# GpSimd takes four low parts at one norm, two at another, and two tiles of the last result

**Profile.** The page is one execution under the profiler, slowest core; times in us unless marked ns, Lnnn a source line. Parts: engine busy times, 40 slices in busy tenths (PEclk is TensorE's granted clock), DMA queues, the critical chain, the costliest instruction groups (busy, mean ns, idle before and its releaser), DMA issues.

```text
span 1708.0 us, 27390 instructions
## 1 busy us (share of the span) xinstructions
PE 1668.6 (98%) x10625; PEld 1602.8 (94%) x10625; DVE 1184.0 (69%) x2276; ACT 664.9 (39%) x1055; POOL 1132.4 (66%) x677
## 2 busy tenths in 40 slices
PE   8999999999999999999999999999999999999997
PEld 3899878797999999999999999999999999999996
DVE  4340334645778789899888888446887888888745
ACT  2545222433334333343433443335444444444432
POOL 1677321132335889887677667778989799989952
PEclk9999999999999999999999999999999999999999
DMA  8555212134214889989999999979999999999951
GB/s 278 206 164 158 77 63 80 45 132 148 75 63 127 293 273 317 337 266 327 353 358 351 360 353 361 337 301 358 405 391 399 371 407 402 402 409 398 400 194 65
DMA packets 192706, 461.27 MB, mean 270 GB/s; under 512 B 21185, under 2 KB 99009, under 8 KB 192449
## 3 DMA queue, kind: packets, MB, share of 16 engines
q1 hardware_dynamic: 79872, 242.31, 39.9%
q0 software_dynamic: 46080, 167.79, 26.3%
q10 hardware_dynamic: 66624, 49.42, 8.7%
HBM read 407.64 MB, written 51.83 MB: 269 GB/s over the span
## 4 chain that ended last, share of the span: by engine, by line
PE 90%; DVE 6%; POOL 2%; issue 1%; DMA 1%; ACT 1%; SPq 0%; DVEq 0%; POOLq 0%
PE ps L936 58%; PE ps L699 18%; PE ps L947 5%; PE ps L719 2%; PE ps L728 1%; POOL tLo L655 1%; POOL ug L665 1%; PE ps L909 1%; DMA raw<-in_w 1%; PE ps L840 1%; PE ps L862 0%; PE ps L850 0%; PE ps L794 0%; POOL mLo L649 0%; DVE hLo L1322 0%
## 5 line engine op out<-in xcount | busy, mean ns | idle before, releaser
L655 POOL TENSOR_TENSOR tLo<-tab,tHi 128x1024 fp32r<-128x1024 f32 x256 | 624.9, 2442 | 144.8 <-ACT tHi L1187 141.8
L1187 ACT CAST tHi<-tab 128x1024 fp32r<-128x1024 f32 x256 | 267.9, 1046 | 288.1 <-PE ps L936 263.9
L936 PE MATMUL ps<-hHi,tLo 128*128 128x384 f32 x1024 | 346.6, 339 | 4.0 <-POOL tLo L655 3.3
L936 PE MATMUL ps<-actHi,tLo 128*128 128x384 f32 x1024 | 342.3, 334 | 1.6 <-POOL tLo L655 1.6
L936 PE MATMUL ps<-hHi,tHi 128*128 128x384 f32 x1024 | 342.2, 334 | 0.0
L936 PE MATMUL ps<-hLo,tHi 128*128 128x384 f32 x1024 | 342.2, 334 | 0.0
L936 PE MATMUL ps<-actLo,tHi 128*128 128x384 f32 x1024 | 342.1, 334 | 0.0
L936 PE MATMUL ps<-actHi,tHi 128*128 128x384 f32 x1024 | 342.0, 334 | 0.0
L643 POOL TENSOR_TENSOR wLo<-raw,wHi 128x1024 fp32r<-128x1024 f32 x53 | 128.3, 2421 | 290.2 <-ACT wHi L1019 290.2
L1588 DVE SCALAR_TENSOR_TENSOR ug<-ug,ps 128x1024 f32<-128x1024 f32 x160 | 190.3, 1217 | 52.4 <-DMA ug<-in_urows,eidx 47.6
L1598 DVE SCALAR_TENSOR_TENSOR ps<-ug,act_s,ps 128x1024 f32<-128x1024 f32 x158 | 202.6, 1282 | 5.4 <-DVE ps L1598 0.5
(11 more groups left out here) (357 smaller groups left out, 2488.7 us busy)
## 6 DMA issues: line engine op xcount, KB each, us to landing
tab<-in_tab SPq DMA_DIRECT2D x256, 512.0 KB, 6.6
raw<-in_w SPq DMA_DIRECT2D x101, 512.0 KB, 4.2
gate_scratch<-stage ACTq DMA_DIRECT2D x48, 512.0 KB, 6.6
gt<-gate_scratch SPq DMA_DIRECT2D x32, 768.0 KB, 6.5
gelu_scratch<-ga ACTq DMA_DIRECT2D x112, 192.0 KB, 5.8
gin<-gelu_scratch SPq DMA_DIRECT2D x112, 192.0 KB, 9.0
ug<-in_urows,eidx POOLq DMA_INDIRECT x160, 6.9
ug<-in_vrows,eidx POOLq DMA_INDIRECT x160, 7.5
```

The lines of the kernel that those rows point to most:

```text
L655: pool.tensor_tensor(tLo[:, n % SPL], tab[:, n % TABS], tHi[:, n % SPL].bitcast(F32), ALU.subtract).then_inc(s_tlo, 1)
L936: last = mm(ps[:, bank, 0:TD], w, x[:, k, 0:TD], start=first, stop=end)
L1187: nc.scalar.copy(tHi[:, n % SPL], tab[:, n % TABS]).then_inc(s_thi, 1)
```

**Timings so far.**

| what | value |
|---|---|
| measured median (3 runs) | 1709.5 us (1708.32 to 1712.36) |
| profiled execution, span | 1708.0 us |
| PE busy | 1668.6 us (98%) |
| DVE busy | 1184.0 us (69%) |
| ACT busy | 664.9 us (39%) |
| POOL busy | 1132.4 us (66%) |
| chain that ended last | PE 90%, DVE 6%, POOL 2% |

**Computes.**

```python
h = rmsnorm(x, g_mix) * (1 + sc1) + sh1
z = h @ w_in                          # conv and mLSTM mixer follow
y = concatenate([group_rmsnorm(y_conv, 8, g_conv), group_rmsnorm(hm, 4, g_mlstm)], -1) @ w_out
x = x + gt1 * y
h = rmsnorm(x, g_ffn) * (1 + sc2) + sh2
x = x + gt2 * peer(h, w_pq, sub_keys, u_tab, v_tab)
return rmsnorm(x, g_final)
```

**Change tried.** Low parts 1, 3, 5 and 7 at the mixer's norm and 3 and 6 at the second norm are made by GpSimd, the latter in two instructions (add the shift, then subtract the high part) where VectorE used one. GpSimd also makes tiles 3 and 7 of y: it multiplies them by the gain before the inverse RMS is ready, and by the inverse RMS after. TensorE and the stores wait on GpSimd's semaphores for these tiles. The diff, without the new semaphores' declarations:

```diff
@@ -100,6 +100,15 @@
 SQUARES_AT = {124: (0, 1), 125: (2, 3), 126: (4,)}
 N_LASTGATE = G_FIRST + (NSTEP - 1) * G_SPAN // NSTEP
 N_YT = NCH + 121
+Y_POOL = (3, 7)
+LO_POOL = ((), (1, 3, 5, 7), (3, 6))
+
+
+def lo_by_vector(made, k):
+    before = sum(KT - len(LO_POOL[m]) for m in range(made))
+    return before + k + 1 - sum(j < k for j in LO_POOL[made])
+
+
 S_YX = 122
 
 
@@ -594,7 +608,10 @@
                     if c % 4 == 3 and c // 4 + 1 < NCH // 4:
                         gates_back(c // 4 + 1)
             for k in range(KT):
-                sp.wait_ge(s_yo, k + 1)
+                if k in Y_POOL:
+                    sp.wait_ge(s_yp, Y_POOL.index(k) + 1)
+                else:
+                    sp.wait_ge(s_yo, k + 1 - sum(j < k for j in Y_POOL))
                 sp.dma_start(o["y"][:, k], yo[:, k]).then_inc(s_out, 16)
             sp.wait_ge(s_out, 16 * (10 + KT))
 
@@ -634,8 +651,26 @@
                                     pattern=[[-NL, NB], [0, NL]], channel_multiplier=1))
             pool.affine_select(out=smask[:], in_=smask[:], compare_op=ALU.is_ge, fill=0.0, base=0,
                                pattern=[[1, TS]], channel_multiplier=-1).then_inc(s_const, 1)
+            def mixer_lo(k):
+
+                pool.wait_ge(s_hhi, KT + k + 1)
+                pool.tensor_tensor(hLo[:, k, 0:T], (xc if k < CT else zq)[:, k % 4], hHi[:, k, 0:T].bitcast(F32), ALU.subtract).then_inc(s_hlp, 1)
+
+            def second_lo(k):
+
+                pool.wait_ge(s_hhi, 2 * KT + k + 1)
+                pool.tensor_scalar(hLo[:, k, 0:TP], hf[:, k, 0:TP], mod[:, 3 * KT + k, 0:1], None, ALU.add).then_inc(s_hls, 1)
+                pool.wait_ge(s_hls, LO_POOL[2].index(k) + 1)
+                pool.tensor_tensor(hLo[:, k, 0:TP], hLo[:, k, 0:TP], hHi[:, k, 0:TP].bitcast(F32), ALU.subtract).then_inc(s_hlp, 1)
+
             for p, (kind, i, u) in enumerate(STREAM):
                 if kind == "unit":
+                    if i == U_OUT + 2:
+                        for k in LO_POOL[1]:
+                            mixer_lo(k)
+                    if i == U_PQ + 1:
+                        for k in LO_POOL[2]:
+                            second_lo(k)
                     if i == AFTER_S[NH - 1]:
                         pool.wait_ge(s_sp, 2)
                         pool.memset(gsel[:].bitcast(F32), 0.0).then_inc(s_gz, 1)
@@ -669,6 +704,13 @@
                 lo_part(n)
                 for q in gathers(n):
                     gather(q)
+            for k in Y_POOL:
+                pool.wait_ge(s_x1, KT + k + 1)
+                pool.tensor_scalar(yo[:, k], xT[:, k], col("g_final", k), None, ALU.mult).then_inc(s_yg, 1)
+            pool.wait_ge(s_rs, 1)
+            for j, k in enumerate(Y_POOL):
+                pool.wait_ge(s_yg, j + 1)
+                pool.tensor_tensor(yo[:, k], yo[:, k], rs[:], ALU.mult).then_inc(s_yp, 1)
 
 
         @block.tensor
@@ -691,7 +733,11 @@
                     if ahead is not None and k + 2 < KT:
                         ahead(k + 2)
                     if made is not None:
-                        pe.wait_ge(s_hlo, made + k + 1)
+                        by_pool = LO_POOL[made]
+                        if k in by_pool:
+                            pe.wait_ge(s_hlp, sum(len(LO_POOL[m]) for m in range(made)) + by_pool.index(k) + 1)
+                        else:
+                            pe.wait_ge(s_hlo, lo_by_vector(made, k))
                     hi, lo = wHi[:, n % 2, k, :], wLo[:, n % 2, k, :]
                     for w, x, first, end in ((lo, hHi, k == 0, False), (hi, hHi, False, False),
                                              (hi, hLo, False, k == KT - 1)):
@@ -879,7 +925,7 @@
             group_rows_out(0)
             pe.wait_ge(s_nst, 1)
             group_rows_out(1)
-            unit(U_OUT, U_OUT, KT, group_rows_out)
+            unit(U_OUT, U_OUT, 1, group_rows_out)
             for n in range(U_OUT + 1, U_PQ):
                 unit(n, max(n - 1, U_OUT))
             pe.wait_ge(s_stc, NH)
@@ -895,7 +941,7 @@
             def query(j):
 
                 n = U_PQ + j
-                unit(n, n - 1, 2 * KT if j == 0 else None)
+                unit(n, n - 1, 2 if j == 0 else None)
 
             def key_scores(j):
 
@@ -1368,7 +1414,8 @@
                 for k in range(KT):
                     if k + 2 < KT:
                         norm_tile(1, k + 2)
-                    lo_tile(1, k)
+                    if k not in LO_POOL[2]:
+                        lo_tile(1, k)
 
             def mod_part(k0, k1, bank, c):
                 link(tt(mod[:, k0:k1], ps[:, bank, c:c + (k1 - k0) * NSEQ].rearrange("p (k s) -> p k s", s=NSEQ),
@@ -1558,9 +1605,8 @@
                 y = (xc if i < CT else zq)[:, i % 4].rearrange("p (h t) -> p h t", h=2)
                 stt(y, y, col("g_conv", i) if i < CT else col("g_mlstm", i - CT), bcast_pair(i),
                     ALU.mult, ALU.mult).then_inc(s_y, 1)
-                if i:
+                if i and i - 1 not in LO_POOL[1]:
                     mixer_lo(i - 1)
-            mixer_lo(KT - 1)
             link(tt(csb[:], csb[:], over(wib[:, NH - 1, TS:TS + NB], DH), ALU.mult))
             tt(csb[:, 0:4], csb[:, 0:4], ps[:, 4, :].rearrange("p (b d) -> p b d", b=4), ALU.add)
             tt(csb[:, 4:8], csb[:, 4:8], ps[:, 5, :].rearrange("p (b d) -> p b d", b=4), ALU.add).then_inc(s_stc, 1)
@@ -1838,9 +1884,11 @@
                 add_square(2, k)
 
             v.wait_ge(s_rms, 3)
-            link(nc.vector.reciprocal(rs[:], rs[:]))
+            nc.vector.reciprocal(rs[:], rs[:]).then_inc(s_rs, 1)
+            v.wait_ge(s_rs, 1)
             for k in range(KT):
-                stt(yo[:, k], xT[:, k], col("g_final", k), rs[:], ALU.mult, ALU.mult).then_inc(s_yo, 1)
+                if k not in Y_POOL:
+                    stt(yo[:, k], xT[:, k], col("g_final", k), rs[:], ALU.mult, ALU.mult).then_inc(s_yo, 1)
 
 
 def kernel(**inputs):
```

More of the change, by code:

```diff
@@ L391, in build @@
         s_hlo = sem("h_lo_ready")
+        s_hlp = sem("h_lo_of_pool_ready")
+        s_hls = sem("h_shifted_by_pool")
         s_whi = sem("w_hi_ready")
@@ L475, in build @@
         s_yo = sem("y_ready")
+        s_yp = sem("y_of_pool_ready")
+        s_yg = sem("y_gained_by_pool")
+        s_rs = sem("inverse_rms_ready")
         s_dch = sem("vector_chain")
```

**Predicted.** The mixer's norm loop was taken as bound by VectorE and TensorE in turn; 0.6 us added there, nothing at the second norm and 1.0 us won at the end sum to -0.4 us: 1709.2 us, range 1707.0 to 1712.0.

**After the run.** New time over old: 1.0068, so slower.

The kernel became slower: 1720.69 us (median of 4 runs, 1720.56 to 1721.45) against 1708.91 us for the kernel before (its three runs above and one more), a ratio of 1.0068 with a 95% interval of 1.0056 to 1.008. That is 11.8 us more.

A forecast was written before the change was run, and what follows sets the result against it.

The forecast's parts named there:

- TensorE and VectorE keep their pace at the mixer's norm: Mixer's norm: VectorE and TensorE bind the loop in turn, odd low parts lie outside this ring, so its pace stays.
- the last low part at the mixer adds 0.6 us: Mixer's norm: GpSimd finishes the last low part near 348.8, TensorE wants it at 347.41 plus about 0.8; about 0.6 us added.
- GpSimd has both low parts of the second norm in time: Second norm: tiles 3 and 6, wanted 2.3 and 4.6 us after its start, are ready by then; nothing gained.
- A slow first use: Rival in the follow-ups, at the second norm's long addition: GpSimd's first use costs some 4 us; no chance given.
- 1.0 us is won at the end: End, y: two fewer tiles save VectorE 1.41 us, the last store queues perhaps 0.4 us, so about 1.0 us is won.
- The 0.4 us put on the last store: End: the store of tile 7 queues behind that of tile 6, for perhaps 0.4 us.
- The strongest way to slower: Mixer: GpSimd's subtraction takes nearer 2.5 us, four odd steps each wait some 1.1 us, 1714 us; slower by over 0.2%: 0.11.

**Why the prediction was wrong.**

It forecast 1709.2 us and no measurable change; the kernel took 1720.69 us, 11.8 us more than before. The main cause is that work was priced on GpSimd as if GpSimd ran beside VectorE for nothing and ended for nothing. Neither holds. In three places one of the two engines waited for the other where GpSimd read SBUF and VectorE's instruction read two tensors from SBUF. And the program did not end before a DRAIN of GpSimd (the instruction at the end of its program) that took 8.56 us after its last work. With one part of the change made at a time the kernel lost 4.0 us (mixer), 4.7 us (second norm) and 5.0 us (y); about 0.7 us in each of the first two came from a wait left at GpSimd's end.

- **That TensorE and VectorE keep their pace at the mixer's norm: right.** The three first odd low parts took 1.37 us on GpSimd (1.3 was expected), beside scalings that read one tensor from SBUF and one from PSUM. From TensorE's matmuls with tile 0 to those with tile 6 it took 9.07 us, and 9.08 before.
- **That the last low part at the mixer adds 0.6 us: right in kind, too small.** It took 2.21 us because VectorE's state multiplication, which reads two tensors from SBUF, ran at the same moment. TensorE's matmuls with tile 7 came 1.5 us late, and the clock that it was granted was then at 1.2 GHz for about 3.4 us, another 1.6 us. With the state multiplication moved behind it the low part took 1.35 us, TensorE waited 0.46 us instead of 1.31, the clock stayed up there, and the kernel lost 1.7 us against the one before instead of 4.0, with an interval of -0.2 to 3.1. So the wait is shown; that it caused the fall of the clock is not, since the clock then fell 62 us later in the same trace.
- **That GpSimd has both low parts of the second norm in time: wrong.** This step had no row for GpSimd's addition and took VectorE's presence to be free. The addition took 5.89 us while VectorE's instructions with two SBUF tensors followed each other without a gap, and 1.56 us when VectorE was idle. It ended 1.44 us after VectorE's first pause, in three kernels in which this pause came at different moments, in one of them because VectorE was made to stop. A slow first use was the rival: in the kernel with the y part alone, the first instruction of this kind took 1.85 us, so it falls. That VectorE's second SBUF tensor is what matters was tested at the end of the kernel (next point); here it is inferred. TensorE lost 3.1 us. Of these, 0.85 us came from work that the step left out altogether: GpSimd also makes the low part of the next unit's weights, and made it later.
- **That 1.0 us is won at the end: wrong twice.** The step counted 4.2 us for VectorE's six scalings, with GpSimd's two multiplications beside them. They took 6.41 us; with the inverse RMS read from PSUM by VectorE they took 4.24 us and the multiplications 1.33 each, as the prediction had assumed. Yet that kernel was still 4 us slower than the one before, because the program's end no longer hung on the stores at all. In the kernel before, GpSimd was done at 1682 us and its DRAIN at 1690.6, hidden under TensorE's last products; in the kernel after it was done at 1710.0, and its DRAIN ended at 1718.6, 0.23 us before the end of the span. The kernel before with GpSimd merely waiting for the last tile of y, computing nothing, took 6.7 us more. The 0.4 us put on the last store, for which the prediction had no row, was too little: after VectorE's last scaling SyncE was issuing stores for 1.03 us instead of 0.36, and then waited 2.4 us for the landing instead of 1.8.
- **The strongest way to slower was named but misplaced.** The prediction saw that a subtraction beside a working VectorE could take longer and put 1714 us on it, as four waits at the mixer. It occurred once there, and at the two other places, which it took to be safe.

The Trainium skill, page "SBUF — State Buffer", section "Who interferes with whom", states that "A DVE instruction with two SBUF inputs contends with a GpSimd instruction that reads SBUF", and that one with at most one SBUF input, outside the two-port modes, does not. The trace agrees: VectorE's scaling took 1.85 us beside a GpSimd multiplication with `xT` and `rs` in SBUF, and 0.77 with `rs` in PSUM.

Not settled: when the clock falls. The waits named above make 1.5 + 3.1 + 4.4 = 9.0 us of the 11.8 (4.4 us is what the end of the kernel lost); the other 2.8 us hold the clock's part. Each trace has, besides one near 51 us, one or two stretches of about 3.4 us at the lower level before TensorE's work ends. In the kernel before it lies near 188 us, as with the second norm's part alone and with the inverse RMS in PSUM; in the kernel after near 348 and 570 us. With the mixer's part alone it lies near 348 and 761 us, with the state multiplication moved near 410 and 761, and with VectorE stopped near 411 and 568. With the y part alone, and in the kernel before with GpSimd waiting at its end, it lies near 760. The last of these computes just what the kernel before does, so the places differ between executions without any change in the work. Such a stretch costs about 1.6 us where TensorE is what the rest waits for. So the kernel after paid for one more than the kernel before in these traces; whether the change brings it, and which part of it, was not tried.

**What to carry to other kernels.**

Before work is moved from VectorE to GpSimd, list what VectorE runs at that moment: here one of the two waited wherever VectorE's instruction had two tensors in SBUF, and neither did where one operand was in PSUM. List also what GpSimd has to make next, since that comes later. Look up when GpSimd is done in the whole program and how long its closing DRAIN is: here 8.56 us were free as long as they lay under other work, and any late duty of GpSimd, even a wait, put them on the end. Where TensorE waits for nothing but one tile, price that wait in full when the tile is moved to a slower engine.

**What the runs showed of the hardware that was not expected.**

- GpSimd's closing DRAIN takes 8.56 to 8.59 us after its last work in all nine traces, whether that was a multiplication or only a wait; SyncE's, VectorE's and ScalarE's end within 0.05 us of their engine's last work.
- GpSimd's addition did not get its turn between VectorE's instructions that followed without a gap (407.02 to 411.47), and ended 1.44 us after the first gap of 0.13 us. But GpSimd's multiplication at the end got in after one of them (1.92 us instead of 1.33). What makes the difference these runs do not show.
- Who waits differs: at the mixer and the second norm GpSimd took longer (2.21 us instead of 1.37, 5.89 instead of 1.56) and VectorE's instructions kept their time but for one; at the end both took longer (VectorE 1.85 us instead of 0.77, GpSimd 1.92 instead of 1.33).
- A wait of TensorE of 1.3 us before its matmuls with tile 7 was followed by some 3.4 us at the lower clock in two of two traces, one of 0.46 us at the same place by none; but such stretches also come at places where no wait was added.
